# Attention values as the stationary operand, two heads in two column tiles, with the softmax division ahead of the transpose

## The chip, the core and the metric

The kernel runs on one core of one Trainium2 chip. A core has TensorE (PE in the profile, its weight loads PEld), VectorE (DVE), ScalarE (ACT), GpSimd (POOL), SyncE (SP), which issues the loads, and 16 DMA engines. Each engine takes its instructions in program order; they wait for one another on semaphores. The metric is the device time of one execution in microseconds (us).

## The reference

One hybrid decoder layer: 512 tokens, width 1024, fp32.

```python
z = x @ w_in                          # q_a,k_a,v_a | indexer | q_m,k_m,v_m,o_m | gates
# group A: 8 heads of 64, sparse causal attention; an indexer picks 128 keys per query
s = einsum('bqhd,bqkhd->bhqk', qb, k_sel) * 64 ** -0.5 - slopes * dist
prob = softmax(s, axis=-1)
y_a = einsum('bhqk,bqkhd->bqhd', prob, v_sel)
# group B: 4 heads of 128, mLSTM (conv, gates, scan over chunks) -> y_m
mix = concatenate([y_a, y_m], axis=-1) @ w_out
x = layer_norm(alpha * x + mix); x = layer_norm(alpha * x + hier_moe(x))
x = x + sigmoid(x @ w_g) * (p @ w_p)
```

The change concerns `softmax` and the product with the values in `y_a`, and the layout in which `y_a` reaches the product with `w_out`.

## The kernel before

**Stages.** Up to 60 us the input, the indexer and the first projections; to 100 us the choice of the keys on DVE (`top_keys`); from there to 297 us the four groups; to 320 us what is called the tail here; then the product with `w_out` and the norm (to 380), the routing (to 403), the experts (to 665) and the second half of the layer.

**The groups.** Group `grp` (0 to 3) has eight steps `j`. In each step PE runs one projection (`project`, 24 matmuls in a split form of fp32, L1507 to L1509): steps 0 to 3 with weights stationary, steps 4 to 7 with tokens stationary. Behind the projection of a step every engine runs its `work(grp, j)`: a piece of the attention (two heads) and of one mLSTM head. Attention of group g begins in step 6 of its own group and goes on through steps 0 to 3 of the next one: `attention(g, 0)` in step 6, `attention(g, 1)` in step 7, `attention(g, 2)` to `attention(g, 5)` in steps 0 to 3 of group g+1. For group 3 there is no next group: these four pieces make up the tail, with no projections between them.

**A unit.** Attention has eight units u per group: head u // 4 of the two, block b = u % 4 of 128 queries, which sees (b+1) x 128 keys. Two units are begun per piece. Each passes: `qk` on PE (L1587); `mask_scores` on DVE (L1034, L1039); `softmax` on ACT (L745: the exponential into `prob`, with the sum of the row); `turn` on PE (L1596: b+1 transposes into `turn_bank`); `copy_turned` on DVE (L1047: into `prob_t`); `pv` on PE (L1608: b+1 matmuls, the turned probabilities stationary, 64 columns of values moving, into 64 columns of `attn_bank`). A unit is turned one piece after its `qk` and multiplied with the values one piece after that. When all eight are done, `attn_out` on DVE (L1054, L1056) divides by the sums and writes rows of `y`. `turn` waits for `prob_t` of the unit before it (one `turn_bank`), and `copy_turned` for the `pv` two units earlier (two `prob_t`).

**What else stands in the steps.** In steps 0 to 3 ACT rounds the next weights to the high part (L680, and 3072 columns at once in step 1, L686), and POOL subtracts to get the low part (L543, L548). In step 2, behind the last two `copy_turned`, DVE runs `lstm_out` (L1116 to L1143) for the head before, in step 3 `attn_out`, `lstm_add` (L1067) and the convolution (L1088 to L1097), for which `lstm_qk` on PE in step 6 (L1628) waits.

**The tail.** `turn_y` (L1683) transposes each of the eight 128-column pieces of `y` on PE into `proj_bank`, in the order of `TURNS` (attention and mLSTM by turns); ACT rounds a piece to `a_hi` (L833), DVE subtracts to `a_lo` (L1186), PE multiplies with `w_out`, whose quarters ACT rounds (L824) and POOL splits (L586). The first of these products waits for seven pieces and the first quarter.

```python
mm = t_.matmul(o, prob_t[:, U % 2, s * P:(s + 1) * P], v_a[:, g % 2, s, hh * DA:(hh + 1) * DA],
               start=s == 0, stop=s == b)
```

Of the kernel before, what the change touches and what calls it, by code (L numbers as in the profile page):

```python
# [4 lines left out]
F32 = mybir.dt.float32  # L5
# [3 lines left out]
ALU = mybir.AluOpType  # L9
# [46 lines left out]
def hybrid_layer(nc, d, out, x1_dram, pair_dram):  # L56
    ctx = ExitStack()
    with ctx:
# [147 lines left out]
        y_flat = y[:, :, :].rearrange("p t c -> p (t c)")  # L206
        HD = DM // 2
# [51 lines left out]
        s_yinv, s_ya = sem("s_yinv"), sem("s_ya")  # L259
# [79 lines left out]
        TURNS = [0, 4, 1, 5, 2, 6, 3, 7]  # L339
        mine = res[:, :].rearrange("p (t c) -> p t c", t=NT)  # L340
# [43 lines left out]
        def _(sp):  # L384
# [23 lines left out]
            for q in range(4):  # L408
                sp.dma_start(raw[:, ORAW[q]:ORAW[q] + GW], d["w_out"][OUT_Q[q], :, :]).then_inc(s_quarter[q], 16)
# [7 lines left out]
            sp.wait_ge(s_yt, NK)  # L417
# [254 lines left out]
        def _(act):  # L672
# [15 lines left out]
            def evacuate(n):  # L688
# [20 lines left out]
                else:  # L709
                    t = j - TALL  # L710
                    if grp >= 2:
                        act.wait_ge(s_pv, 8 * (grp - 1))
# [25 lines left out]
            def softmax(g, u):  # L738
# [4 lines left out]
                if u == 0 and g >= 1:  # L743
                    act.wait_ge(s_yinv, g)
# [175 lines left out]
        def _(dve):  # L920
# [1035 lines left out]
```

## Time and profile before

| | us |
|---|---|
| three runs | 750.93, 751.52, 752.80 (median 751.52) |
| the profiled execution | 750.55 |
| its span | 748.8 |
| PE busy | 653.2 |
| DVE, POOL, ACT busy | 338.9, 208.8, 178.6 |

A timeline row has the start, the length, the engine, the line, the operation, output <- inputs and how often; in brackets the idle time of the engine ahead of it and who ended it. Matmuls are pipelined: what a matmul costs is the step from one start to the next, not its length. An fp32 matmul leaves two records. POOL's spans are rough.

### The profile page before, as it was taken

What the parts mean: (1) busy time and instruction counts of PE and PEld (TensorE: products, weight loads), DVE (VectorE), ACT (ScalarE), POOL (GpSimd) and SP (SyncE); (2) the same over time, 40 slices, a digit from 0 to 9 for tenths busy, and PEclk for the clock granted to TensorE, in tenths of its full rate; (3) what the DMA queues carried; (4) which work ended last, traced back from release to release, by engine and by line L of the source; (5) the groups of instructions that cost most, each with busy time, mean ns of one, the idle gap of its engine ahead of it and who ended that gap; (6) DMA issues with size and microseconds to landing.
All of it is one profiled execution on the core that took longest, in us unless ns stands there. A gap on an engine that the chain in (4) does not pass through costs nothing.

```text
span 748.8 us, 10018 instructions
## 1 busy us (share of the span) xinstructions
PE 653.2 (87%) x3782; PEld 456.1 (61%) x3782; DVE 338.9 (45%) x791; ACT 178.6 (24%) x344; POOL 208.8 (28%) x177
## 2 busy tenths in 40 slices
PE   4999649999999999899644999999999988866997
PEld 3768537787787788678532555555555544422776
DVE  3389995284265254654863211111112211148932
ACT  5264112422423313710120111111111111132230
POOL 7215400540451130450202233333333331112300
PEclk9959779999999999999875999999999999989899
DMA  6402300130130050029287688999999999957002
GB/s 242 170 1 85 140 1 0 57 141 1 56 113 1 1 224 1 2 95 397 104 347 311 232 325 296 405 416 415 413 414 415 415 416 415 414 196 285 1 35 78
DMA packets 30438, 151.21 MB, mean 202 GB/s; under 512 B 7308, under 2 KB 7564, under 8 KB 16432
## 3 DMA queue, kind: packets, MB, share of 16 engines
q1 hardware_dynamic: 23984, 142.08, 48.0%
q0 software_dynamic: 6400, 8.42, 3.1%
q8 instruction: 32, 0.52, 0.3%
q14 instruction: 22, 0.18, 0.1%
HBM read 148.36 MB, written 14.68 MB: 218 GB/s over the span
## 4 chain that ended last, share of the span: by engine, by line
PE 56%; DVE 12%; DMA 6%; SPq 5%; issue 3%; ACT 1%; POOL 0%; DVEq 0%; POOLq 0%; ACTq 0%
PE bank L1798 15%; PE bank L1813 8%; PE bank L1507 7%; PE bank L1509 7%; PE bank L1508 7%; SPq L422 5%; DMA raw<-in_w_exp_dram 4%; PE bank L1587 3%; PE bank L1788 2%; PE bank L1596 2%; PE bank L1608 2%; DVE res L1482 1%; DVE res L1207 1%; DVE res L1092 1%; PE bank L1637 1%
## 5 line engine op out<-in xcount | busy, mean ns | idle before, releaser
L1437 DVE COPY rows_x<-bank 128x128 f32<-128x128 f32 x40 | 11.7, 292 | 194.9 <-issue 101.3
L1507 PE MATMUL bank<-w_hi,a_hi 128*128 128x384 f32 (+1 forms) x256 | 95.7, 374 | 3.2 <-DVE w_lo L1491 1.7
L1508 PE MATMUL bank<-w_lo,a_hi 128*128 128x384 f32 (+1 forms) x256 | 94.0, 367 | 0.0
L1509 PE MATMUL bank<-w_hi,a_lo 128*128 128x384 f32 (+1 forms) x256 | 93.9, 367 | 0.0
L633 POOL DMA_INDIRECT pair_dram<-rows_x,row_put x40 | 40.5, 1013 | 166.7 <-ACT rows_x L872 166.7
L1507 PE MATMUL bank<-a_hi,w_hi 128*128 128x512 f32 (+1 forms) x176 | 70.9, 403 | 11.3 <-POOL w_lo L543 9.9
L543 POOL TENSOR_TENSOR w_lo<-raw,w_hi 128x1024 fp32r<-128x1024 f32 x19 | 45.2, 2386 | 120.8 <-ACT w_hi L680 120.7
L1798 PE MATMUL bank<-raw,rows_x 128*64 128x256 f32 x544 | 65.4, 392 | 7.0 <-DMA raw<-in_w_exp_dram 5.4
L1508 PE MATMUL bank<-a_lo,w_hi 128*128 128x512 f32 (+1 forms) x176 | 68.9, 391 | 0.0
L1509 PE MATMUL bank<-a_hi,w_lo 128*128 128x512 f32 (+1 forms) x176 | 68.7, 390 | 0.0
L1798 PEld LDWEIGHTS bank<-raw,rows_x 128*64 128x64 f32 x544 | 40.2, 141 | 36.3 <-issue 14.6
L1798 PE MATMUL bank<-slots,rows_x 128*64 128x256 f32 x512 | 58.5, 380 | 3.2 <-DMA slots<-in_w_exp_dram 3.2
L1507 PEld LDWEIGHTS bank<-w_hi,a_hi 128*128 128x128 f32 x256 | 49.1, 192 | 14.3 <-issue 5.1
L1798 PEld LDWEIGHTS bank<-slots,rows_x 128*64 128x64 f32 x512 | 36.8, 137 | 29.4 <-issue 12.0
L627 POOL DMA_INDIRECT y<-x_dram,row_got x40 | 41.2, 1030 | 46.3 <-DVE row_put L1373 24.5
L1509 PEld LDWEIGHTS bank<-w_hi,a_lo 128*128 128x128 f32 x256 | 49.1, 192 | 5.2
L1508 PEld LDWEIGHTS bank<-w_lo,a_hi 128*128 128x128 f32 x256 | 49.1, 192 | 4.8
L867 ACT ACTIVATE pa<-bank 128x128 f32<-128x128 f32 x40 | 11.1, 277 | 147.3 <-PE bank L1798 147.3
L872 ACT ACTIVATE rows_x<-bank 128x512 f32<-128x512 f32 x40 | 23.9, 597 | 91.3 <-PE bank L1813 91.3
L1507 PEld LDWEIGHTS bank<-a_hi,w_hi 128*128 128x128 f32 (+1 forms) x176 | 33.2, 189 | 18.2 <-POOL w_lo L543 9.9
L1509 PEld LDWEIGHTS bank<-a_hi,w_lo 128*128 128x128 f32 (+1 forms) x176 | 33.1, 188 | 7.1
L1508 PEld LDWEIGHTS bank<-a_lo,w_hi 128*128 128x128 f32 (+1 forms) x176 | 33.3, 189 | 6.3
(238 smaller groups left out, 1016.6 us busy)
## 6 DMA issues: line engine op xcount, KB each, us to landing
raw<-in_w_exp_dram SPq DMA_DIRECT2D x42, 1024.0 KB
slots<-in_w_exp_dram SPq DMA_DIRECT2D x36, 1024.0 KB
rows_x<-in_w_exp_dram SPq DMA_DIRECT2D x12, 1024.0 KB
raw<-in_w_in_dram SPq DMA_DIRECT2D x19, 512.0 KB, 3.8
raw<-in_w_wide_dram SPq DMA_DIRECT2D x4, 1536.0 KB, 6.6
y<-in_w_exp_dram SPq DMA_DIRECT2D x6, 1024.0 KB
raw<-in_w_out_dram SPq DMA_DIRECT2D x4, 1024.0 KB, 7.8
raw<-pair_dram SPq DMA_DIRECT2D x4, 1024.0 KB, 8.7
```

Of the source, the lines that this page charges most:

```text
L422: sp.dma_start(pieces[s][q], src).then_inc(s_ew[s][q], 16)
L543: g.tensor_tensor(ring(w_lo, i), raw[:, r * PW:(r + 1) * PW], ring(w_hi, i).bitcast(F32), ALU.subtract).then_inc(s_wlo, 1)
L627: g.indirect_dma_start(out=x_got[s], out_offset=None, in_=x1_halves, in_offset=bass.IndirectOffsetOnAxis(ap=row_got[:, c:c + 1], axis=0), ...
L633: g.indirect_dma_start(out=pair_halves, out_offset=bass.IndirectOffsetOnAxis(ap=row_put[:, c:c + 1], axis=0), in_=y_out[s], in_offset=None ...
L872: a.activation(y_out[s], bank[4 + s % 2][:, :], ACT.Copy).then_inc(s_outa, 1)
L1507: t_.matmul(o, lh, rh, start=first, stop=False)
L1508: t_.matmul(o, lh, rl, start=False, stop=False)
L1509: return t_.matmul(o, ll, rh, start=False, stop=last)
L1587: t_.matmul(score_bank[U % 2][:, 0:(b + 1) * P], q_t[rows, g % 2, b * P:(b + 1) * P], k_t[rows, g % 2, 0:(b + 1) * P], start=True, stop=Tr ...
L1596: mm = t_.transpose(turn_bank[:, s * P:(s + 1) * P], prob[:, U % 2, s * P:(s + 1) * P], ident[:, :])
L1798: mm = t_.matmul(gu_bank[par][f * SEATS:(f + 1) * SEATS, 0:2 * P], xt[par][:, at_:at_ + SEATS], expert_rows(s, q)[:, c, f * 2 * P:(f + 1) ...
L1813: mm = t_.matmul(bank[4 + par][half * SEATS:(half + 1) * SEATS, :], ht[:, f * SEATS:(f + 1) * SEATS], expert_rows(s, 2)[:, 2 * half + f, : ...
```

## The change

1. `normalise` (DVE, new): ahead of the piece's masks, one reciprocal of the two sums and one multiply in place for each of the two units of the piece before. `turn` waits for it, no longer for `softmax`.
2. `pv(g, b)` multiplies both heads of a block: the values are stationary (128 x 64 each), the turned probabilities move (128 columns), and the two heads write partitions 0 to 63 and 64 to 127 of the same 128 columns of `attn_bank`. All four run in the last two pieces. The first head's turned blocks are kept in a buffer of their own (`prob_t0`).
3. `attn_out` is a plain copy: `attn_bank` now holds channels by tokens. The attention half of `y` is stored so (`y_a`), and its four `turn_y` go; ACT and DVE read `y_a` in place of `proj_bank`.
4. The fourth quarter of `w_out`, which lands where `prob_t0` lies, waits for the last `pv`; the router's weights wait for the four `turn_y` left.

```diff
+        prob_t0 = scratch[:, 5120:6400]
+        y_a = y_flat[:, 0:NG * SEQ].rearrange("p (k t) -> p k t", k=NG)
+        def y_columns(k):
+            return y_a[:, k, :] if k < NG else proj_bank[k % 2][:, :]
...
+                if q == 3:
+                    sp.wait_ge(s_pv, NT * NG)
...
+            def normalise(g, j):
+                hh, b = 2 * j // NT, 2 * j % NT
+                dve.wait_ge(s_exp, 8 * g + 2 * j + 2)
+                v.reciprocal(row_inv[:, b:b + 2, hh:hh + 1], row_sum[:, b:b + 2, hh:hh + 1]).then_inc(s_yinv, 1)
+                dve.wait_ge(s_yinv, 4 * g + j + 1)
+                for e in range(2):
+                    part = prob[:, e, 0:(b + e + 1) * P]
+                    v.tensor_scalar(part, part, row_inv[:, b + e, hh:hh + 1], None, ALU.mult).then_inc(s_norm, 1)
...
             def attn_out(g):
-                dve.wait_ge(s_pv, 8 * (g + 1))
...
-                v.reciprocal(row_inv, row_sum).then_inc(s_yinv, 1)
...
-                v.tensor_tensor(y[:, :, g * P:(g + 1) * P].rearrange("p t (h c) -> p t h c", h=2),
...
+                dve.wait_ge(s_pv, NT * (g + 1))
+                v.tensor_copy(y_a[:, g, :], attn_bank[:, :]).then_inc(s_ya, 1)
...
             def attention(g, j):
+                if 1 <= j <= 4:
+                    normalise(g, j - 1)
...
-                    v.tensor_tensor(a_lo[:, k, :], proj_bank[i % 2][:, :], a_hi[:, k, :].bitcast(F32),
+                    v.tensor_tensor(a_lo[:, k, :], y_columns(k), a_hi[:, k, :].bitcast(F32),
...
-                pe.wait_ge(s_exp, U + 1)
+                pe.wait_ge(s_norm, U + 1)
...
-            def pv(g, u):
+            def pv(g, b):
+                pe.wait_ge(s_probt, 8 * g + NT + b + 1)
...
                 for s in range(b + 1):
-                    mm = t_.matmul(o, prob_t[:, U % 2, s * P:(s + 1) * P], v_a[:, g % 2, s, hh * DA:(hh + 1) * DA],
-                                   start=s == 0, stop=s == b)
+                    for hh in range(2):
+                        rows = slice(hh * DA, (hh + 1) * DA)
+                        mm = t_.matmul(attn_bank[rows, b * P:(b + 1) * P], v_a[:, g % 2, s, rows],
+                                       turned(hh * NT + b)[:, s * P:(s + 1) * P], start=s == 0, stop=s == b)
...
-                    if 2 <= j <= 5:
-                        pv(g, 2 * j - 4 + e)
+                    if 4 <= j <= 5:
+                        pv(g, 2 * j - 8 + e)
```

DVE in steps 1 and 2 of a group, before (L1047 is `copy_turned`, L1116 the start of `lstm_out`):

```order
L1047 COPY raw<-bank4 128x256 [waits s_pv,s_turn]
L1047 COPY raw<-bank4 128x384 [waits s_pv,s_turn]
L1047 COPY raw<-bank4 128x512 [waits s_pv,s_turn]
L1116 SCALAR_TENSOR_TENSOR small<-pa 128x4 [waits s_pow,s_hid]
L1119 TENSOR_TENSOR small<-small,em_col 128x4 [waits s_post]
```

The same place in the changed kernel (L1064 and L1068 are `normalise`, L1078 is `copy_turned`, L1140 the start of `lstm_out`):

```order
L1078 COPY raw<-bank4 128x256 [waits s_pv,s_turn]
L1064 RECIPROCAL small<-small 128x2 [waits s_exp]
L1068 TENSOR_SCALAR raw<-raw,small 128x384 [waits s_yinv]
L1068 TENSOR_SCALAR raw<-raw,small 128x512
L1078 COPY raw<-bank4 128x384 [waits s_pv,s_turn]
L1078 COPY raw<-bank4 128x512 [waits s_pv,s_turn]
L1140 SCALAR_TENSOR_TENSOR small<-pa 128x4 [waits s_pow,s_hid]
```

A reciprocal and two multiplies, which wait for the exponentials, stand ahead of the last two copies.

DVE in the tail, from the copies of the second piece to the start of `lstm_out`, before (L1186 makes `a_lo`, L1054 and L1056 are `attn_out`):

```order
L1047 COPY raw<-bank4 128x256 [waits s_pv,s_turn]
L1186 TENSOR_TENSOR a_lo<-bank0,a_hi 128x512 [waits s_yhi]
L1186 TENSOR_TENSOR a_lo<-bank1,a_hi 128x512 [waits s_yhi]
L1047 COPY raw<-bank4 128x384 [waits s_pv,s_turn]
L1047 COPY raw<-bank4 128x512 [waits s_pv,s_turn]
L1186 TENSOR_TENSOR a_lo<-bank0,a_hi 128x512 [waits s_yhi]
L1186 TENSOR_TENSOR a_lo<-bank1,a_hi 128x512 [waits s_yhi]
L1054 RECIPROCAL small<-small 128x8 [waits s_ya,s_exp,s_pv]
L1056 TENSOR_TENSOR y<-bank5,small 128x4x128 [waits s_yinv]
L1186 TENSOR_TENSOR a_lo<-bank0,a_hi 128x512 [waits s_yhi]
```

The same place in the changed kernel (L1212 makes `a_lo`, L1082 is `attn_out`):

```order
L1078 COPY raw<-bank4 128x256 [waits s_pv,s_turn]
L1212 TENSOR_TENSOR a_lo<-y,a_hi 128x512 [waits s_yhi]
L1212 TENSOR_TENSOR a_lo<-bank1,a_hi 128x512 [waits s_yhi]
L1064 RECIPROCAL small<-small 128x2 [waits s_exp]
L1068 TENSOR_SCALAR raw<-raw,small 128x384 [waits s_yinv]
L1068 TENSOR_SCALAR raw<-raw,small 128x512
L1078 COPY raw<-bank4 128x384 [waits s_pv,s_turn]
L1078 COPY raw<-bank4 128x512 [waits s_pv,s_turn]
L1212 TENSOR_TENSOR a_lo<-y,a_hi 128x512 [waits s_yhi]
L1212 TENSOR_TENSOR a_lo<-bank0,a_hi 128x512 [waits s_yhi]
L1082 COPY y<-bank5 128x512 [waits s_pv]
L1212 TENSOR_TENSOR a_lo<-y,a_hi 128x512 [waits s_yhi]
```

The multiplies stand behind two subtractions of the piece before, and every second subtraction reads `y` in place of a bank.

PE in step 2 of a group, behind the projection, before (L1596 is `turn`, L1608 `pv`):

```order
L1596 MATMUL bank4<-ident,raw 128x128 [waits s_probt,s_exp]
L1596 MATMUL bank4<-ident,raw 128x128 x2
L1608 MATMUL bank5<-pa,raw 128x64 [waits s_probt]
L1596 MATMUL bank4<-ident,raw 128x128 [waits s_probt,s_exp]
L1596 MATMUL bank4<-ident,raw 128x128 x3
L1608 MATMUL bank5<-pa,raw 128x64 [waits s_probt]
L1608 MATMUL bank5<-pa,raw 128x64
```

The same place in the changed kernel (L1622 is `turn`, L1635 `pv`):

```order
L1622 MATMUL bank4<-ident,raw 128x128 [waits s_probt,s_norm]
L1622 MATMUL bank4<-ident,raw 128x128 x2
L1635 MATMUL bank5<-raw,pa 64x128 [waits s_ya,s_evac,s_probt]
L1635 MATMUL bank5<-raw,pa 64x128
L1622 MATMUL bank4<-ident,raw 128x128 [waits s_probt,s_norm]
L1622 MATMUL bank4<-ident,raw 128x128 x3
L1635 MATMUL bank5<-raw,pa 64x128 [waits s_probt]
L1635 MATMUL bank5<-raw,pa 64x128 x3
```

The transposes wait for the multiplies, and twice as many value matmuls of half the stationary width stand here; those of steps 0 and 1 are gone.

## Rows read from the trace of the kernel before

**Rows 1.** The page, part 4: the chain that ended last, by engine

```profile
PE 56%; DVE 12%; DMA 6%; SPq 5%; issue 3%; ACT 1%; POOL 0%; DVEq 0%; POOLq 0%; ACTq 0%
```

**Rows 2.** Timeline of PE, group 2, steps 1 to 6, without projections

```profile
198.59 0.91 PE L1587 MATMUL bank<-pa 64*128 64x384 f32 x2
...
199.60 0.78 PE L1608 MATMUL bank<-pa,raw 128*128 128x64 f32 x6
...
201.64 1.00 PE L1608 MATMUL bank<-pa,raw 128*128 128x64 f32 x8
...
208.02 0.49 PE L1596 MATMUL bank<-ident,raw 128*128 128x128 f32 x3
...
209.49 0.63 PE L1596 MATMUL bank<-ident,raw 128*128 128x128 f32 x4 [0.81 <-DVE raw L1047]
209.96 0.56 PE L1608 MATMUL bank<-pa,raw 128*128 128x64 f32 x4
215.90 1.67 PE L1608 MATMUL bank<-pa,raw 128*128 128x64 f32 x14
...
231.82 1.77 PE L1628 MATMUL bank<-pa 128*128 128x512 f32 x4 [0.50 <-DVE pa L1097]
```

**Rows 3.** Timeline of PE in the expert stage: matmuls in two column tiles

```profile
430.88 3.62 PE L1798 MATMUL bank<-slots,rows_x 128*64 128x256 f32 x32
434.43 0.33 PE L1805 MATMUL bank<-ident,pa 128*128 128x128 f32 x1
```

**Rows 4.** Timeline of DVE, 169 to 400 us

```profile
211.22 1.03 DVE L1116 SCALAR_TENSOR_TENSOR small<-pa 128x4 f32<-128x4 f32 x1
...
216.06 1.11 DVE L1135 TENSOR_SCALAR pa<-pa,small 128x128 f32<-128x128 f32 x4 [1.13 <-POOL small L566]
...
323.92 5.39 DVE L1135 TENSOR_SCALAR pa<-pa,small 128x128 f32<-128x128 f32 x4 [1.13 <-POOL small L566]
```

**Rows 5.** Timeline of POOL, 110 to 330 us

```profile
202.97 6.80 POOL L548 TENSOR_TENSOR w_lo<-raw,w_hi 128x3072 fp32r<-128x3072 f32 x1 [0.28 <-ACT w_hi L686]
209.84 2.40 POOL L543 TENSOR_TENSOR w_lo<-raw,w_hi 128x1024 fp32r<-128x1024 f32 x1
...
261.46 6.81 POOL L548 TENSOR_TENSOR w_lo<-raw,w_hi 128x3072 fp32r<-128x3072 f32 x1 [9.90 <-ACT w_hi L686]
...
309.19 4.55 POOL L586 TENSOR_TENSOR w_lo<-raw,w_hi 128x2048 fp32r<-128x2048 f32 x1 [23.12 <-ACT w_hi L824]
314.04 4.54 POOL L586 TENSOR_TENSOR w_lo<-raw,w_hi 128x2048 fp32r<-128x2048 f32 x1 [0.31 <-ACT w_hi L824]
...
323.85 4.60 POOL L586 TENSOR_TENSOR w_lo<-raw,w_hi 128x2048 fp32r<-128x2048 f32 x1
```

**Rows 6.** Timeline of ACT: the last exponentials of a group

```profile
203.32 0.63 ACT L745 ACTIVATE raw<-raw,small 128x384 f32<-128x384 f32 x1
...
203.92 0.73 ACT L745 ACTIVATE raw<-raw,small 128x512 f32<-128x512 f32 x1
```

**Rows 7.** Timeline of PE in the tail

```profile
311.32 0.49 PE L1596 MATMUL bank<-ident,raw 128*128 128x128 f32 x3
...
314.47 1.04 PE L1683 MATMUL bank<-ident,y 128*128 128x128 f32 x8
```

**Rows 8.** Timeline of PE: the first product with `w_out`

```profile
320.11 0.50 PE L1507 MATMUL bank<-w_hi,a_hi 128*128 128x512 f32 x1 [1.41 <-DVE a_lo L1186]
```

**Rows 9.** Timeline of ACT in the tail: rounding of `y` and of `w_out`

```profile
306.22 1.08 ACT L833 ACTIVATE a_hi<-bank 128x512 fp32r<-128x512 f32 x2 [0.17 <-PE bank L1683]
...
311.08 1.08 ACT L833 ACTIVATE a_hi<-bank 128x512 fp32r<-128x512 f32 x2
```

**Rows 10.** Timeline of PE: the same four matmuls after idle time and without

```profile
110.56 3.19 PE L1628 MATMUL bank<-pa 128*128 128x512 f32 x4 [10.97 <-DVE pa L1097]
...
290.57 1.67 PE L1628 MATMUL bank<-pa 128*128 128x512 f32 x4
```

**Rows 11.** Windows of PE: busy time (records), then the granted clock as a share

```profile
110.00:114.60 4.60, 4.04 (x9) 0.63 0.00 0
```

More of the change, by code:

```diff
@@ L330, in hybrid_layer, with turned @@
         TB_FIXED, TB_REST, TB_BLOCK = 9, 8, 9
+        def turned(u):
+            hh, b = u // NT, u % NT
+            return prob_t[:, b % 2, 0:(b + 1) * P] if hh else prob_t0[:, MO[b]:MO[b] + (b + 1) * P]
         def group(m, q):
@@ L416, in _ @@
             sp.dma_start(r_bias, d["r_bias"].partition_broadcast(P)).then_inc(s_rb, 16)
-            sp.wait_ge(s_yt, NK)
+            sp.wait_ge(s_yt, HM)
             sp.dma_start(wr_raw, d["w_router"]).then_inc(s_wr, 16)
@@ L711, in evacuate @@
                     if grp >= 2:
-                        act.wait_ge(s_pv, 8 * (grp - 1))
+                        act.wait_ge(s_pv, NT * (grp - 1))
                         act.wait_ge(s_mnum, grp - 1)
@@ L831, in _ @@
                         round_out(3)
-                    act.wait_ge(s_yt, i + 1)
-                    a.activation(a_hi[:, TURNS[i], :], proj_bank[i % 2][:, :], ACT.Copy).then_inc(s_yhi, 1)
+                    k = TURNS[i]
+                    if k < NG:
+                        act.wait_ge(s_proj, NSTEP)
+                        act.wait_ge(s_ya, k + 1)
+                    else:
+                        act.wait_ge(s_yt, j + 1)
+                    a.activation(a_hi[:, k, :], y_columns(k), ACT.Copy).then_inc(s_yhi, 1)
                 if j < 3:
@@ L1141, in lstm_out @@
                 assert n[0] == POST * (h + 1), n
-                v.scalar_tensor_tensor(out=y[:, :, (4 + h) * P:(5 + h) * P], in0=o_m[:, h % 2, :, :], scalar=1.0,
+                v.scalar_tensor_tensor(out=y_m[:, :, h * P:(h + 1) * P], in0=o_m[:, h % 2, :, :], scalar=1.0,
                                        in1=hid, op0=ALU.add, op1=ALU.mult).then_inc(s_ym, 1)
             def attention(g, j):
+                if 1 <= j <= 4:
+                    normalise(g, j - 1)
                 for e in range(2):
@@ L1676, in _, with turn_y @@
             pe.wait_ge(s_evac, NSTEP)
-            def turn_y(i):
-                k = TURNS[i]
-                pe.wait_ge(*((s_ya, k + 1) if k < 4 else (s_ym, k - 3)))
-                if i >= 2:
-                    pe.wait_ge(s_ylo, i - 1)
+            def turn_y(h):
+                pe.wait_ge(s_ym, h + 1)
+                if h >= 2:
+                    pe.wait_ge(s_ylo, 2 * h - 2)
                 for t in range(NT):
-                    mm = t_.transpose(proj_bank[i % 2][:, t * P:(t + 1) * P], y[:, t, k * P:(k + 1) * P], ident[:, :])
+                    mm = t_.transpose(y_columns(NG + h)[:, t * P:(t + 1) * P], y_m[:, t, h * P:(h + 1) * P], ident[:, :])
                 mm.then_inc(s_yt, 1)
@@ L1687, in _ @@
                 work(NG, j)
-                turn_y(2 * j)
                 if j < 3:
-                    turn_y(2 * j + 1)
+                    turn_y(j)
             def token_major(q, t, place):
@@ L1711, in _ @@
             token_major(2, 2, 1)
-            turn_y(7)
+            turn_y(3)
             token_major(2, 3, 1)
```

26 lines of the change are left out of this document (10 added, 16 removed).

## The prediction

> **What bounds the kernel now.** Read in this order: the page's chain, the timeline of PE through one change of groups, then those of DVE, POOL and ACT in the same stretch. The chain is 56% PE [rows 1]. In the groups PE goes from one matmul to the next; what it waits for there are short waits, 0.81 us for a `copy_turned` in step 2 and 0.50 us for the convolution in step 6 [rows 2]. So a microsecond of PE taken away in steps 7, 0 and 1 is a microsecond gained, up to what DVE allows. The tail is a hand-to-hand of PE, DVE and ACT, and ends at 320.11 where PE waits 1.41 us for the last `a_lo` [rows 8]. Behind it, routing and experts begin where this stage ends, so what is gained or lost before 320 us I carry to the end one to one. The sum is made against the profiled execution, 750.55 us; the median of the three runs, 751.52, lies 1.0 above it. A measurement of this kernel can tell 0.3% (2.25 us) from no change.
>
> **The change part by part.** Times are in the clock of before, middle change of groups, with `qk` of step 1 held at 198.59.
>
> *Value matmuls.* Before, four records of `pv` last 0.56, six 0.78, eight 1.00: 0.11 us for each further one [rows 2]. After, as many records of 128 columns and half the stationary width. The nearest row is the experts' L1798, also two column tiles: 32 records of 256 columns in 3.55 us, 0.11 each [rows 3], while a full-width transpose record of 128 columns takes (209.96 - 209.49) / 4 = 0.12 [rows 2]. Twice the columns at the same price: the two tiles run at once. So a record of 128 columns costs between 0.055 (half of L1798) and 0.11 (no less than L1798's); I take 0.055, since L1798 has the same form. Steps 0 and 1 lose 6 and 14 records: -0.6 and -1.5 us. Steps 2 and 3 get 12 + 28 records at 0.055, 2.2 us, where 6 + 14 at 0.11 stood, 2.2 (the 14 of step 3 from 215.90, 1.67 [rows 2]): nothing, but +2.2 at the upper end.
>
> At the change from L1798 to the full-width L1805 the 3.55 us leave at most 0.14 over 32 x 0.107 [rows 3]; six such changes per group arise, up to 0.6 us, and I take 0.3 in all. The Trainium skill (TensorEngine Tiling (Array Packing), Tiling Modes) says that a change of tiling mode drains the engine. By it each of the six pays and the sum would be 0.3 per group higher; by the row less than that is left.
>
> *The multiplies, step 7.* They run behind `lstm_weight` on DVE, and the first `turn` of a group waits for a reciprocal and a multiply; a 128-column DVE operation of this form takes 1.11 / 4 = 0.28 [rows 4]. PE covers part with `qk`; +0.2 per group. For 384 and 512 columns no row of the form exists; from 0.28 to four times that, I take 0.4 each.
>
> *The multiplies, step 2: the term that decides.* Rows 4 and 5 lie side by side. At 323.92 DVE's L1135, a tensor_scalar from SBUF to SBUF in place as the new multiply is, took 5.39 for four; at 216.06 it took 1.11. POOL's L586 had begun at 323.85 and ended at 328.45; 323.92 + 5.39 = 329.31, which is 328.45 plus less than the four's own time. At 211.22 a four-column operation with two SBUF inputs took 1.03 and ended with POOL's L543 (209.84 + 2.40 = 212.24). So such DVE operations stand still until POOL's running TENSOR_TENSOR has ended. The copies and masks, which read PSUM, stand in the same stretches and don't.
> The multiplies of units 6 and 7 wait for the last exponential, which ends at 203.92 + 0.73 = 204.65 [rows 6]; with the reciprocal they are ready at about 204.9. POOL's 6.80 us L548 began at 202.97 and ends at 209.77 [rows 5]: ACT rounds that piece ahead of these exponentials, so POOL is always first. Held for 4.9 us, the first multiply is done at 210.2 and `turn` starts at 210.25, against 208.02 [rows 2]. PE has its projection done at 208.02 - 1.5 = 206.5 and waits 3.75 us. From `turn` to the next projection: +0.2 (four records and a mode change ahead of the copy). Thus +2.45 there; the 0.50 us wait of step 6 [rows 2], where DVE is late and not PE, takes up some of it (0 to 0.5; I take 0.35): +2.1. With -0.6 (step 0) and +0.2 (step 7) a change of groups costs **+1.7**.
> The third change has POOL's piece from 261.46 to 268.27 [rows 5], which ends 10.2 us behind its `qk` of step 1 (at 258.03) in place of 11.2, and no wait in step 6: 2.45 - 0.95 - 0.6 + 0.2 = **+1.1**. Three changes: 2 x 1.7 + 1.1 = **+4.5**. The lower end for each, were nothing held, is -1.6 (below).
> The multiply has one scalar where L1135 has two; that it is held like L1135 is taken from the nearest row. The Trainium skill (SBUF — State Buffer, Who interferes with whom) states a rule under which it might go free: a DVE operation with at most one SBUF input, outside the two-port modes, doesn't contend with GpSimd, while in such a mode the first to issue keeps the shared ports for the whole instruction. The multiply has one SBUF input. By the free half of that rule the sum is the first rival's, 746.8; by the row of L1135, which has one tensor input too and stood still, it is 762.5.
>
> *The tail.* Four `turn_y` go: eight transposes last 1.04 [rows 7], so 2.1 us of PE for sixteen, and 20 records of `pv` in its first two pieces. But these lie beside other work: ACT's chain of exponential, rounding of `y` and of `w_out` stays. Walked from step 7: the first rounding of `y` starts at 305.9 for 306.22 [rows 9]; POOL's first L586 runs from 308.9 to 313.45 for 309.19 to 313.74 [rows 5]. The multiplies of units 4 and 5 now stand behind two subtractions, and are issued at 308.1 and 308.35, just ahead of it. The next subtraction has two SBUF inputs (`y_a`, `a_hi`), is ready at 312.1 and is held to 313.45; it, the one behind and a reciprocal end at 315.0. POOL's second L586 begins when ACT has rounded the second quarter, 2.96 us after `y`'s second rounding [rows 5, 9], which starts at 311.4: 314.4 to 318.95. So the last two multiplies are issued 0.6 us too late and wait until 318.95. `turn` at 319.45 for 311.32 [rows 7]: +8.1. From there to the first product with `w_out` before: 320.11 - 311.32 = 8.8. After: `turn` 0.35, `pv` 0.3, copy 0.65, `turn` 0.5, `pv` 0.6, copy 0.8, last `pv` 1.25 (behind `turn_y` and its neighbour), `attn_out` 0.8, rounding 0.85 (ACT still has the third quarter), subtraction 0.8: 6.9. Sum: 8.1 - 1.9 = **+6.2**.
> PE then has idled 9 us, from about 310.4, behind the second `turn_y`. After 10.97 us without work four L1628 took 3.19 for 1.67, at a mean granted clock of 0.63, part at 1.2 GHz [rows 10, 11]. Between 0 and 1.6 us (the work on the path behind `turn` once more); I take **+1.2**. For the 3.75 us waits of the changes I take no fall of the clock; at 1.5 us each that is the upper end.
> The fourth quarter of `w_out` now loads at about 324 us, 13 us ahead of its rounding; the router's weights as before: 0.
>
> Sum: 4.5 + 6.2 + 1.2 = +11.9; 750.55 + 11.9 = **762.5 us**.
>
> **The rivals.**
> *The multiplies aren't held* (the form with one operation and one scalar goes past POOL, unlike L1135's two). Place: step 2 of groups 1 to 3. It decides from the point where the first multiply ends by 207.5 rather than 210.2: then the 1.5 us of step 1 stay gained. Price per change: -1.5 - 0.6 + 0.2 + 0.3 = -1.6; the tail still has the multiplies behind two subtractions in DVE's order, +1. 3 x -1.6 + 1 = -3.8: 746.8 us, faster. For it: no row has exactly this form; against it: L1135 is the nearest there is.
> *The last multiplies slip in.* The 0.6 us in the tail is a difference of long sums. If the multiply is issued before POOL's second piece, `turn` starts at 315.4, 4.0 earlier, and the idle time is 5 us: 762.5 - 4.0 - 1.0 = 757.5.
> *POOL goes twice.* At 209.84 the next L543 stands ready 0.07 us behind L548 [rows 5]. If it takes its turn before the waiting multiply, each of the first two changes costs 2.4 more: 767.3. Against it: DVE has waited longer.
> *The column tiles don't overlap.* Records at 0.11: +2.2 in steps 2 and 3 of four groups, 771. L1798 speaks against it.
>
> **How the numbers follow.** Forecast 0.55; multiplies not held 0.17; slip in 0.15; POOL twice 0.10; no overlap 0.03. Predicted is the forecast's 762.5, whose own range is 759 to 766. The range must reach to the cases at 757.5 and 767.3, and takes in a fall of the clock in one change and a tail 3 us cheaper: 754 to 769, which leaves out 746.8 and 771, 0.20. Faster by over 0.3%: 0.13 (most of the 0.17); within: 0.07 (the rest, and a slip-in with a cheap step 2); slower: 0.80.
>
> **What would show it.** In DVE's rows: the first multiply of step 2 with some 5 us, ending with POOL's L548; in PE's waits: `turn` waiting for them 3.75, 3.75 and 2.8 us, and 8 to 9 in the tail; `pv` records in pairs of equal start. Wrong would be: multiplies of 0.4 us under a running L548; a gap of PE in step 0 or 1; or a stage behind 320 us that takes up the shift.

## The result and the profile after

The changed kernel takes 773.44 us (median of six runs, 772.3 to 774.37) against 753.48 for the kernel before, beside it on the same chips: a ratio of 1.0269, 95% interval 1.0244 to 1.0293. Forecast were 762.5 us, 754 to 769. The sign was right, the size was not: the forecast added up +11.9 us, and the medians lie 20.0 apart. The two profiled spans, 748.8 and 772.6 us, lie 23.8 apart, because the profiled execution of before took 750.55, less than each of its six runs, and that of the changed kernel 774.37, the most of its six.

The page of the changed kernel: its head, the first lines of part 1, the granted clock of part 2, and the chain, which answers to [rows 1].

```profile
span 772.6 us, 10022 instructions
...
PE 664.2 (86%) x3766; PEld 455.7 (59%) x3766; DVE 362.8 (47%) x835; ACT 178.3 (23%) x344; POOL 208.2 (27%) x177
...
PEclk9959779989979989969986799999999999989899
...
PE 60%; DVE 11%; DMA 6%; SPq 3%; issue 3%; ACT 2%; ACTq 0%; POOLq 0%; DVEq 0%
PE bank L1823 15%; PE bank L1533 8%; PE bank L1838 8%; PE bank L1534 8%; PE bank L1535 8%; DMA raw<-in_w_exp_dram 4%; DVE raw L1068 3%; SPq L436 2%; PE bank L1813 2%; PE bank L1613 2%; PE bank L1622 2%; PE bank L1635 2%; DVE res L1508 1%; DVE res L1233 1%; PE bank L1664 1%
```

The granted clock of the kernel before, for comparison:

```profile
PEclk9959779999999999999875999999999999989899
```

New on the chain is DVE's L1068, the multiply of `normalise`, with 3%. And PE is busy for 11 us longer (664.2 against 653.2), although it has no more to multiply: waiting alone doesn't do that, a lower clock does. The row of tenths shows where: counted from 0, slices of 19.3 us, an 8, a 7 and an 8 in slices 8, 11 and 14, which are the three changes of groups, and a 6 in slice 17, the tail. Before the change all four are a 9.

Where the time goes is read best between marks that every kernel has. I take the start of the row of three `turn` records of unit 2 in each group (before: 131.11, 190.59, 250.04, 303.19 us; after: 133.67, 198.63, 263.55, 320.48), the first product with `w_out` (320.11; 342.35) and the end of the span. Each column is the length of a stretch minus the same stretch of the kernel before (131.11, 59.48, 59.45, 53.15, 16.92 and 428.68 us), and each row comes from one profiled execution. A "change" is the stretch from one group's mark to the next one's.

| kernel | to the first mark | change 1 | change 2 | change 3 | tail | behind it | median us | ratio to before |
|---|---|---|---|---|---|---|---|---|
| after | +2.6 | +5.5 | +5.5 | +3.8 | +5.0 | +1.6 | 773.44 | 1.0269 |
| POOL waits | +1.3 | +5.7 | +4.9 | -1.4 | +9.5 | +1.1 | 772.40 | 1.0233 |
| PE filled | +1.2 | +2.7 | +2.7 | +1.3 | +8.5 | +2.9 | 769.94 | 1.0203 |
| no multiplies | -0.2 | -1.0 | -1.0 | -1.5 | +2.6 | +1.3 | 750.81 | 0.9965 |
| multiplies alone | +1.4 | +5.3 | +5.4 | +2.9 | +5.9 | +1.0 | 773.87 | 1.0270 |
| POOL short | +1.9 | -2.2 | -2.2 | -1.4 | +4.8 | +1.5 | 753.25 | 0.9994 |
| ACT multiplies | +0.7 | -0.8 | -0.8 | -1.3 | +4.8 | +1.6 | 755.14 | 1.0022 |
| tail order | +0.8 | +5.1 | +5.2 | +3.7 | +5.0 | -0.8 | 771.99 | 1.0253 |
| ACT, tail order | +2.5 | -0.9 | -0.8 | -1.3 | +4.9 | +0.7 | 756.44 | 1.0029 |
| ACT, POOL late | +0.7 | -2.2 | -2.2 | -1.3 | +9.8 | +0.0 | 754.18 | 0.9985 |
| ACT, POOL late, tail 2 | +2.7 | -2.2 | -2.1 | -1.3 | +1.2 | +1.3 | 750.16 | 0.9920 |
| before, POOL late | -0.1 | -0.8 | -0.8 | +0.0 | 0.0 | +0.9 | 751.75 | 0.9976 |

The columns "to the first mark" and "behind it" are not to be read to the microsecond. Nine of these kernels run the same instructions up to the first mark, and stand at +0.7 to +2.7 there; behind the tail the rows go from -0.8 to +2.9.

The forecast had +4.5 for the three changes together; they cost 14.7. Here is the second, as [rows 2, 5] show it of before. First PE's timeline.

```profile
213.62 0.39 PE L1535 MATMUL bank<-a_hi,w_lo 128*128 128x512 f32 x1
217.36 0.90 PE L1622 MATMUL bank<-ident,raw 128*128 128x128 f32 x3 [3.35 <-DVE raw L1068]
218.19 0.70 PE L1635 MATMUL bank<-raw,pa 128*64 128x128 f32 x4
220.40 1.08 PE L1622 MATMUL bank<-ident,raw 128*128 128x128 f32 x4 [1.52 <-DVE raw L1078]
221.42 1.12 PE L1635 MATMUL bank<-raw,pa 128*64 128x128 f32 x8
222.47 0.80 PE L1533 MATMUL bank<-a_hi,w_hi 128*128 128x512 f32 x1
223.06 0.63 PE L1534 MATMUL bank<-a_lo,w_hi 128*128 128x512 f32 x1
...
226.70 0.40 PE L1534 MATMUL bank<-a_lo,w_hi 128*128 128x512 f32 x1
...
230.00 1.75 PE L1635 MATMUL bank<-raw,pa 128*64 128x128 f32 x28
```

The timelines of DVE, then its two multiplies one by one, and of POOL in the same stretch:

```profile
212.13 0.17 DVE L1064 RECIPROCAL small<-small 128x2 f32<-128x2 f32 x1 [2.69 <-ACT raw L759]
212.33 7.46 DVE L1068 TENSOR_SCALAR raw<-raw,small 128x384 f32<-128x384 f32 x2
219.71 0.55 DVE L1078 COPY raw<-bank 128x384 f32<-128x384 f32 x1
```

```profile
212.33 4.98 DVE L1068 TENSOR_SCALAR raw<-raw,small 128x384 f32<-128x384 f32 x1
...
217.23 2.56 DVE L1068 TENSOR_SCALAR raw<-raw,small 128x512 f32<-128x512 f32 x1
```

```profile
207.67 2.40 POOL L557 TENSOR_TENSOR w_lo<-raw,w_hi 128x1024 fp32r<-128x1024 f32 x1 [7.51 <-ACT w_hi L694]
210.34 6.75 POOL L562 TENSOR_TENSOR w_lo<-raw,w_hi 128x3072 fp32r<-128x3072 f32 x1 [0.27 <-ACT w_hi L700]
217.05 2.46 POOL L557 TENSOR_TENSOR w_lo<-raw,w_hi 128x1024 fp32r<-128x1024 f32 x1
```

Three things are to be seen. Of the 7.46 us of the two multiplies the first has 4.98: it is issued under POOL's L562 and ends with it, at 217.31 against 217.09. The second has 2.56 and ends 0.3 us behind POOL's next piece, L557, which had begun at 217.05. Behind the second multiply stands the copy of unit 6 (219.71), for which the second `turn` waits 1.52 us instead of 0.81. And from 217.36 on everything on PE is slow: a transpose comes every 0.21 us and a matmul of 512 columns every 0.43, up to 226.5, and then every 0.23 us as before. The windows say the same of the clock.

```profile
core 0: us, PE busy (x) PEld busy (x) DVE busy (x) ACT busy (x) POOL busy (x), PEclk, DMA share, GB/s
...
188.00:217.30 29.30, 25.84 (x117) 18.64 (x117) 14.32 (x38) 11.84 (x21) 11.71 (x4) 0.98 0.11 37
217.30:223.00 5.70, 4.12 (x20) 2.74 (x21) 3.30 (x4) 0.00 (x0) 2.21 (x1) 0.50 0.84 303
223.00:253.00 30.00, 30.00 (x163) 25.84 (x162) 17.26 (x44) 7.41 (x21) 5.16 (x6) 0.94 0.04 14
...
325.00:343.00 18.00, 11.65 (x62) 7.50 (x63) 9.46 (x26) 9.20 (x14) 9.04 (x2) 0.61 0.10 30
```

A granted clock of 0.50 is 1.2 GHz; before the change the same stage (199 to 215 us) had 1.00, 2.4 GHz. It falls behind 3.35 us without work here, and it falls in the tail, where it is 0.61 in the mean.

The tail, by its rows of PE (they answer to [rows 7, 8]), DVE and POOL:

```profile
325.39 0.47 PE L1622 MATMUL bank<-ident,raw 128*128 128x128 f32 x1 [1.72 <-DVE raw L1068]
...
332.24 0.90 PE L1622 MATMUL bank<-ident,raw 128*128 128x128 f32 x3 [2.90 <-DVE raw L1068]
...
342.35 0.69 PE L1533 MATMUL bank<-w_hi,a_hi 128*128 128x512 f32 x1 [2.24 <-DVE a_lo L1212]
```

```profile
331.58 0.15 DVE L1064 RECIPROCAL small<-small 128x2 f32<-128x2 f32 x1
331.76 0.82 DVE L1068 TENSOR_SCALAR raw<-raw,small 128x384 f32<-128x384 f32 x2
```

```profile
332.55 4.51 POOL L600 TENSOR_TENSOR w_lo<-raw,w_hi 128x2048 fp32r<-128x2048 f32 x1 [2.04 <-ACT w_hi L838]
```

The last two multiplies go 0.79 us ahead of POOL's second piece and are not held; PE waits 2.90 us for them and not 8 to 9.

### The profile page after: what moved, and what is told of

The parts are those of the page before. It is cut to its first block, busy times and chain, and to the rows that moved or that the text cites. A ratio compares the mean times of both kernels' runs of the same rounds, so it can differ in the third digit from the quotient of the medians.

```text
span 772.6 us, 10022 instructions
## 1 busy us (share of the span) xinstructions
PE 664.2 (86%) x3766; PEld 455.7 (59%) x3766; DVE 362.8 (47%) x835; ACT 178.3 (23%) x344; POOL 208.2 (27%) x177
## 4 chain that ended last, share of the span: by engine, by line
PE 60%; DVE 11%; DMA 6%; SPq 3%; issue 3%; ACT 2%; ACTq 0%; POOLq 0%; DVEq 0%
PE bank L1823 15%; PE bank L1533 8%; PE bank L1838 8%; PE bank L1534 8%; PE bank L1535 8%; DMA raw<-in_w_exp_dram 4%; DVE raw L1068 3%; SPq L436 2%; PE bank L1813 2%; PE bank L1613 2%; PE bank L1622 2%; PE bank L1635 2%; DVE res L1508 1%; DVE res L1233 1%; PE bank L1664 1%
## 5 line engine op out<-in xcount | busy, mean ns | idle before, releaser
L1533 PE MATMUL bank<-a_hi,w_hi 128*128 128x512 f32 (+1 forms) x176 | 73.7, 419 | 11.3 <-POOL w_lo L557 9.9
L557 POOL TENSOR_TENSOR w_lo<-raw,w_hi 128x1024 fp32r<-128x1024 f32 x19 | 45.2, 2386 | 126.6 <-ACT w_hi L694 126.6
L1534 PE MATMUL bank<-a_lo,w_hi 128*128 128x512 f32 (+1 forms) x176 | 71.8, 408 | 0.0
L1535 PE MATMUL bank<-a_hi,w_lo 128*128 128x512 f32 (+1 forms) x176 | 71.2, 405 | 0.0
L1533 PEld LDWEIGHTS bank<-a_hi,w_hi 128*128 128x128 f32 (+1 forms) x176 | 35.1, 200 | 19.8 <-POOL w_lo L557 9.9
L1535 PEld LDWEIGHTS bank<-a_hi,w_lo 128*128 128x128 f32 (+1 forms) x176 | 34.8, 198 | 7.6
```

What stands on the lines that cost most here:

```text
L557: g.tensor_tensor(ring(w_lo, i), raw[:, r * PW:(r + 1) * PW], ring(w_hi, i).bitcast(F32), ALU.subtract).then_inc(s_wlo, 1)
L1533: t_.matmul(o, lh, rh, start=first, stop=False)
L1534: t_.matmul(o, lh, rl, start=False, stop=False)
L1535: return t_.matmul(o, ll, rh, start=False, stop=last)
```

## The experiments

**What is lost: the hold, the clock, or the new form?** The first four runs.

*POOL waits.* In POOL's program, ahead of the wide subtraction of groups 1 to 3:

```diff
                 if grp is not None and j == 1:
+                    if grp:
+                        pool.wait_ge(s_norm, 8 * grp)
                     split_wide(grp)
```

> The changed kernel with one wait more: POOL starts its 6.8 us split_wide of a group only when all multiplies of the group before are done. Theory (POOL holds the multiplies of step 2, and the waits of 3.35, 3.35 and 2.42 us that follow bring TensorE's clock to 1.2 GHz for 10.2, 10.2 and 6.8 us): both go at all three changes, so a change of groups, which cost 5.45 us at the second, gains about 1.7 instead, as the rival 'not held' had it. 772.6 - 2 x 7.1 - 5.4 = 753 us of span, some 754 measured; multiplies of 0.4 us and a granted clock of 1.00 from 145 to 290 us. Rival A (the loss lies in the value matmuls' new form and its changes of tiling, or in the multiplies' own time): above 766. Rival B (the clock falls at the changes whatever POOL does): the waits of PE go and the half-speed stretches stay, about 763.

Measured: 772.40 us (ratio 1.0233, 1.0188 to 1.0278). Step 2 did what the theory said, and the time did not. DVE's timeline at the first change, and PE's first matmul of step 6 behind it:

```profile
146.13 0.81 DVE L1070 TENSOR_SCALAR raw<-raw,small 128x384 f32<-128x384 f32 x2
...
151.28 2.54 DVE L1142 SCALAR_TENSOR_TENSOR small<-pa 128x4 f32<-128x4 f32 x1
153.85 2.32 DVE L1145 TENSOR_TENSOR small<-small,em_col 128x4 f32<-128x4 f32 x1
```

```profile
175.34 2.08 PE L1657 MATMUL bank<-pa 128*128 128x512 f32 x2 [3.71 <-DVE pa L1123]
```

Both multiplies take 0.81 us, and PE has its old wait of 0.82 in step 2. But POOL's 6.77 us piece, now at 147.03, and the L557 behind it hold operations of `lstm_out`, four columns wide, for 2.54 and 2.32 us. The convolution is that much later, `lstm_qk` of step 6 waits 3.71 us where it waited 0.56 before, and the clock falls there. The hold has moved from one SBUF to SBUF operation to the next. Only at the third change, where no piece of POOL follows and DVE has time, is the gain kept (-1.4). My theory of the place was right; that the loss would end with it was wrong.

*PE filled.* On PE, ahead of the two `turn` of step 2, transposes of the identity that nobody reads:

```diff
+                    if j == 4 and g < NG - 1:
+                        fill(g, ((28, 28, 20) if e == 0 else (10, 10, 3))[g])
                     if 1 <= j <= 4:
                         turn(g, 2 * j - 2 + e)
```

> The changed kernel with transposes of no use (28, 28 and 20 of the identity into a free score bank, then 10, 10 and 3) where PE waits in step 2 for the two multiplies; nothing else moves. It measures the price of the clock alone: the waits of the multiplies stay, PE isn't idle in them. Theory: no stretch at 1.2 GHz at the three changes, which saves, from the second turn to the end of the next projection, 9.60 us against 6.41 of before less 0.1 of new records, so 3.1, 3.1 and about 2.4: 773.4 - 8.6 = 765 us. Rival (the slow clock there is covered by DVE or comes from something else): 773, or later by what the transposes overrun.

Measured: 769.94 us (1.0203, 1.0151 to 1.0255). PE's timeline at the first change (L1628 are the added transposes), and the window around it:

```profile
151.10 0.55 PE L1622 MATMUL bank<-ident,raw 128*128 128x128 f32 x3 [0.34 <-DVE raw L1068]
...
154.16 0.63 PE L1622 MATMUL bank<-ident,raw 128*128 128x128 f32 x4 [0.90 <-DVE raw L1078]
...
155.65 0.39 PE L1534 MATMUL bank<-a_lo,w_hi 128*128 128x512 f32 x1
```

```profile
145.00:160.00 15.00, 13.76 (x90) 11.29 (x90) 11.38 (x18) 2.34 (x6) 9.26 (x3) 1.00 0.47 171
```

The multiplies are held as before (7.5 us), PE is not idle, and the clock stays at 2.4 GHz. That takes 2.8, 2.8 and 2.5 us from the three changes (5.5 - 2.7 and so on), 8.0 together, where I had expected 8.6. The total gained only 3.5, because in this run the tail went the other way: of its last two multiplies only the first went ahead of POOL's second piece (322.41 against 322.50), the second was held, and the tail cost 8.5 instead of 5.0. So the clock's price at the changes is shown stage by stage, in one trace, and not by the total.

*No multiplies.* `normalise` is not called and `turn` waits for `s_exp`; the division is left out.

> The changed kernel without reciprocals and multiplies (the division by the sums is left out altogether); turn waits for the exponentials as before the change. It measures the swap of the stationary side alone. Theory: steps 0 and 1 give 2.06 us per change, no wait comes in step 2, the tail is shorter by transposes that lie beside other work: per change -1.8, tail 0 to -2, so 5 to 7 us faster than before: some 746 us. Rival A (column tiles or changes of tiling cost as much as the records save): 753 or above.

Measured: 750.81 us (0.9965, 0.9945 to 0.9986). The swap alone gains 1.0, 1.0 and 1.5 us at the changes, not 1.8: what PE saves in steps 0 and 1 comes back as a wait of 1.05 us in step 6, for DVE's convolution. Column tiles are no loss. But the tail costs 2.6 here without any multiply: a subtraction that reads `y_a` takes 2.77 us (at 307.31) under POOL's first piece of `w_out`, and PE then waits 3.65 us for the copy behind it.

*Multiplies alone.* The kernel before with `normalise` and a plain copy in `attn_out`, `pv` as it was.

> The kernel before with the reciprocals and multiplies alone: probabilities divided ahead of the transpose, value matmuls in the old form, attn_out a plain copy. Theory: POOL holds the multiplies as in the changed kernel, but PE has 2.06 us more to do in steps 0 and 1, so it waits about 1.3 us for the first multiply instead of 3.35 and the clock stays at 2.4 GHz there: each change costs 1.3 + 0.7 + 0.2, three of them 6, the tail 3 to 5: 762 to 765 us. Rival (the clock falls here too): 3.1, 3.1 and 2.4 more, 772.

Measured: 773.87 us (1.0270, 1.0237 to 1.0304): the rival, and the whole loss without the swap. PE's timeline at the first change:

```profile
151.95 0.55 PE L1601 MATMUL bank<-ident,raw 128*128 128x128 f32 x3 [1.85 <-DVE raw L1049]
...
155.00 1.09 PE L1601 MATMUL bank<-ident,raw 128*128 128x128 f32 x4 [2.33 <-DVE raw L1056]
...
157.16 0.63 PE L1513 MATMUL bank<-a_lo,w_hi 128*128 128x512 f32 x1
```

PE arrives 2 us later, so it waits 1.85 and not 3.35 us; POOL sets when `turn` starts, in both kernels. What the swap saves ahead of that point is spent waiting. And the clock falls here too: behind the wait of 1.85 us it is still up (three transposes in 0.55 us at 151.95), behind the next, of 2.33 us, it is down (four in 1.09 at 155.00, for 0.63 at full clock).

**Is POOL the whole cause, and where can the work go?**

*POOL short.* The subtraction of L562 does 8 of its 3072 columns in groups 1 to 3; the low part of those weights is left out.

```diff
-                g.tensor_tensor(wide(w_lo), wide_raw, wide(w_hi).bitcast(F32), ALU.subtract).then_inc(s_widelo, 1)
+                n = 8 if grp else 3072
+                g.tensor_tensor(wide(w_lo)[:, 0:n], wide_raw[:, 0:n], wide(w_hi).bitcast(F32)[:, 0:n],
+                                ALU.subtract).then_inc(s_widelo, 1)
```

> The changed kernel, in which POOL's wide subtraction of groups 1 to 3 does 8 of its 3072 columns (so the low part of those weights is left out, some 6.7 us of POOL a group); DVE, PE and ACT do the changed kernel's work. Theory (POOL's lock is the whole cause at the changes of groups): multiplies of 0.4 us, no wait of PE in step 2, none of the later DVE operations late, a granted clock of 1.00 there: changes of -0.7 to -1.5 each, total 753 to 757 us with the tail as it is. Rival (the multiplies' own 1 us of DVE and the value matmuls' form cost what is lost): above 763.

Measured: 753.25 us (0.9994, 0.9972 to 1.0017). The changes gain 2.2, 2.2 and 1.4 us with multiplies, swap and column tiles all in place. DVE's rows at the second change:

```profile
204.02 0.81 DVE L1070 TENSOR_SCALAR raw<-raw,small 128x384 f32<-128x384 f32 x2
...
213.56 1.12 DVE L1161 TENSOR_SCALAR pa<-pa,small 128x128 f32<-128x128 f32 x4 [1.13 <-POOL small L582]
```

Against the changed kernel this one POOL instruction is worth 7.7, 7.6 and 5.1 us: 20.4. This is more than the 14.7 that were lost, because what the swap saves, and most of what POOL held before the change, now counts as well. By *PE filled* 8.0 of it are the clock's; that the other 12.4 are the waits' is a difference, not a measurement.

*ACT multiplies.* DVE keeps the reciprocal; the two multiplies of step 2 go to ACT for groups 0 to 2.

```diff
                     softmax(g, 2 * j + 1)
+                if j == 3 and g < NG - 1:
+                    act.wait_ge(s_yinv, 4 * g + 4)
+                    for e in range(2):
+                        part = prob[:, e, 0:(3 + e) * P]
+                        a.activation(part, part, ACT.Identity, scale=row_inv[:, 2 + e, 1:2]).then_inc(s_norm, 1)
```

> The changed kernel with the two multiplies of step 2 (units 6 and 7 of groups 0 to 2) on ACT; POOL, DVE's other work and the tail are as in the changed kernel. Theory (POOL's lock on DVE's SBUF to SBUF operations is the cause, and here nothing of DVE is pushed behind POOL's 6.8 us): the changes of groups go as without multiplies (-1.0, -1.0, -1.5 in that run) with 0.3 each for step 7, the tail keeps its 5 to 8.5 and 1.3 behind it: 754 to 757 us. Rival (the loss moves on, as it did when POOL was made to wait: to the lstm chain of DVE and step 6): 763 or above.

Measured: 755.14 us (1.0022, 0.9998 to 1.0046), as expected. PE waits 0.85 us in step 2, and POOL has not moved. What DVE still loses to POOL in the second change are rows of `lstm_out`:

```profile
209.38 2.00 DVE L1145 SCALAR_TENSOR_TENSOR small<-pa 128x4 f32<-128x4 f32 x1
...
215.18 3.26 DVE L1164 TENSOR_SCALAR pa<-pa,small 128x128 f32<-128x128 f32 x4 [1.13 <-POOL small L580]
```

Before the change the same two pieces of POOL cost less: the first of these rows took 1.03 us and the second 1.11 [rows 4], and L1143 behind them 2.74 for 0.69.

**The tail.**

*Tail order.* In the changed kernel, DVE's order behind the groups, and a wait of POOL for the last multiply ahead of `split_out(0)` (several statements are joined to a line here):

```diff
+            pool.wait_ge(s_norm, 8 * NG)
             split_out(0)
...
+            work(NG, 0); normalise(NG - 1, 2); y_low(0); y_low(1)
+            work(NG, 1); normalise(NG - 1, 3); work(NG, 2)
+            for i in range(2, 6): y_low(i)
+            work(NG, 3); y_low(6); lstm_out(NG - 1); y_low(7)
```

(`y_low(i)` is the wait and the `a_lo` subtraction of piece i; `attention(3, j)` no longer calls `normalise` for j = 3 and 4.)

> The changed kernel with another order in the tail alone: on DVE the last two pairs of multiplies go ahead of the a_lo subtractions that they stood behind, four subtractions go behind the last two copies, and POOL starts its first split_out when the last multiply is done. Theory (the 4.97 us that the changed kernel loses from the first turn of group 3 to the first product with w_out come from multiplies behind subtractions and from the slow clock behind those waits): the stretch takes no longer than before the change, so 5 to 7 us go: 767 us. Rival (ACT's chain of exponentials and roundings sets the tail): 771 or above.

Measured: 771.99 us (1.0253, 1.0208 to 1.0298): the tail still costs 5.0. PE waits less for the multiplies (1.50 us) and then 6.03 us for an `a_lo`, as one subtraction takes 5.04 us (at 330.99) under POOL's second piece.

*ACT, tail order.* Both edits.

> Both edits together: the multiplies of units 6 and 7 of groups 0 to 2 on ACT, and the other order of the tail. Theory: the two gains add up, 754 to 757 less 5 to 8: 747 to 751 us, below the kernel before (753). Rival: either edit's loss moves on and it stays above 757.

Measured: 756.44 us (1.0029, 1.0004 to 1.0054), no gain over ACT alone. DVE's row says why, and PE's what it cost:

```profile
315.83 4.78 DVE L1213 TENSOR_TENSOR a_lo<-y,a_hi 128x512 fp32r<-128x512 f32 x1
```

```profile
324.51 0.80 PE L1548 MATMUL bank<-w_hi,a_hi 128*128 128x512 f32 x1 [5.60 <-DVE a_lo L1213]
```

Since the change, a subtraction of an attention piece reads `y_a` from SBUF and not a PSUM bank. With `a_hi` it has two SBUF inputs, and POOL's second `split_out` holds it. Once more the hold moved on.

*ACT, POOL late.* As ACT multiplies, and in groups 1 and 2 POOL's pieces of steps 2 and 3 run behind `mask_decay` and the convolution:

```diff
                     mask_decay(grp)
+                    if 0 < grp < NG - 1:
+                        pool.wait_ge(s_conv, 2 * grp + 2)
+                        split(piece_at(n - 2) + RING)
+                        split(piece_at(n - 1) + RING)
```

> The kernel with the multiplies of step 2 on ACT, and two of POOL's 2.4 us subtractions of groups 1 and 2 (the rounded weights' low parts of steps 2 and 3) moved behind the convolution of step 4, where DVE has no operation from SBUF to SBUF. In the run with ACT alone they held DVE's L1145 (2.00 us) and L1164 (3.26 us for four), and PE waited 1.04 us in step 6. Theory (those holds set step 6): changes of -2.1, -2.1 and -1.3 as in the run with a short POOL piece, against -0.8, -0.8 and -1.3: some 2.7 us below the run with ACT alone, 752 us. Rival (step 6 is set by DVE's own work): no change, 755.

Measured: 754.18 us (0.9985, 0.9959 to 1.0011). The changes are as expected to 0.1 us (-2.2, -2.2, -1.3), and PE has no wait in step 6. But this run's tail cost 9.8 us. DVE's multiplies in it, POOL's piece and PE's wait:

```profile
309.52 4.76 DVE L1078 TENSOR_SCALAR raw<-raw,small 128x384 f32<-128x384 f32 x2
```

```profile
309.17 4.50 POOL L605 TENSOR_TENSOR w_lo<-raw,w_hi 128x2048 fp32r<-128x2048 f32 x1 [0.91 <-ACT w_hi L848]
```

```profile
313.94 0.90 PE L1632 MATMUL bank<-ident,raw 128*128 128x128 f32 x3 [8.62 <-DVE raw L1078]
```

This is the tail as it was forecast: the multiplies 0.35 us behind POOL's second piece, and 8.62 us of waiting.

*ACT, POOL late, tail 2.* The same with the other order of the tail, where `split_out(1)` also waits for `s_ylo` = 7, seven subtractions.

> The same, with the other order in the tail, where POOL's second split_out also waits until seven of the eight a_lo subtractions are done (in the last order tried it held one of them for 4.78 us, and PE waited 5.60). Theory: the first product with w_out then follows the first turn of group 3 within 1 to 2 us of the time before the change instead of 5: 3 to 4 us below the run without it, 748 to 749 us, faster than the kernel before by 0.6%. Rival (the slow clock in the tail and ACT's chain eat it up): 752.

Measured: 750.16 us against 754.25 (0.9920, 0.9888 to 0.9952): the tail costs 1.2 and the kernel is faster than before. POOL's second piece now holds an operation that has time (L1155 of `lstm_out`, 4.55 us).

*Before, POOL late.* The POOL edit alone, in the kernel before.

> The kernel before with POOL's two subtractions moved behind the convolution, as in the fastest run, and nothing else. It tells how much of that run's gain is POOL's order and how much the changed form. Theory (before, the hold of L1116 is 0.88 us at the first two changes, and PE waits 0.56 and 0.50 us in step 6): 1 us at most, 0.1%, no difference that can be measured. Rival (the order of POOL alone makes the gain): 750 to 751 us, 0.5% faster.

Measured: 751.75 us (0.9976, 0.9958 to 0.9994). POOL's order gives 0.8 us at two changes, and by the medians 1.65 us, where the run above gained 4.1. The rest belongs to the changed form together with the multiplies on ACT and the other order of the tail: at the three changes it is 1.3 to 1.4 us each (-2.2, -2.1, -1.3 against -0.8, -0.8, 0.0). No run has that tail in the kernel before.

## Why the prediction missed

**Value matmuls: right.** From the mark to the end of step 1's projection PE works 17.25 us before (190.59 to 208.02, less a wait of 0.18) and 15.38 after (198.63 to 217.36, less the wait of 3.35): -1.87, forecast -2.1. The 28 records of step 3 take 231.68 - 230.00 = 1.68 us, 0.060 each for 0.055; 1.67 before [rows 2]. They start in pairs, as forecast: two at 230.00, the next two 0.14 to 0.20 us later.

**Changes of tiling: a little too small.** Where POOL waits, the first `turn` of step 2 stands 2.83 us ahead of the next projection (147.66 to 150.49), 2.30 before: +0.53 where I had +0.2. How much of that is the changes of tiling, and how much the copy that now stands behind four value records in place of two, no run separates. The sentence of the Trainium skill that I weighed (TensorEngine Tiling (Array Packing), Tiling Modes), by which each change drains the engine and which made the sum 0.3 per group higher, comes nearer; a drain by itself was not measured.

**Step 7: right for three groups.** In group 1, +0.1 us: the first `turn` is 8.05 us later than before (188.84 for 180.79), and PE was 7.93 late ahead of it. In group 0, which the sum left out, PE waits 0.75 us for the first multiply. Behind that wait the same instructions went two ways: in the changed kernel and two others (*ACT, tail order* and *ACT, POOL late, tail 2*) the granted clock from 122 to 134 us was 0.86 and the first mark came 2.5 to 2.7 us later than before, in three more (*ACT multiplies*, *Tail order*, *ACT, POOL late*) it was 1.00 and the mark came 0.7 to 0.8 us later.

**The held multiply: right.** Forecast 4.9 us and an end with POOL's wide piece; 4.98, 4.98 and 4.99 measured. PE waits 3.35, 3.35 and 2.42 us for 3.75, 3.75 and 2.8. POOL short shows that this one instruction is the cause. The first rival falls with it: the multiply has one SBUF input and is held all the same. The Trainium skill (SBUF — State Buffer, Who interferes with whom) lists `tensor_scalar` among the operations that can enter a two-port mode and says that whichever issues first keeps the shared ports for the whole instruction; the trace agrees. The reciprocal of two columns, 0.17 us under the running L562, went free.

**The second multiply: the step that I had as a rival and placed wrongly.** "POOL goes twice" had POOL's next piece ahead of both multiplies. It went between them: the second took 2.57 us, and 0.47 at the third change, where no piece of POOL follows. With the clock held up, the three changes cost 2.7 + 2.7 + 1.3 = 6.7 for 4.5: 2.2 us, nearly all of it at the two changes where POOL's next piece follows.

**"For the 3.75 us waits of the changes I take no fall of the clock": the step that failed.** It fell at all three, for 8.0 us, as *PE filled* shows. I had even written the upper end, 1.5 us each; it is 2.5 to 2.8. The row I leaned on, [rows 10], showed a fall behind 10.97 us, and none in the trace of before showed that 3 us are safe.

**The tail: the rival came.** "The last multiplies slip in": the `turn` of unit 6 starts 3.6 us later than the group's mark alone would give (332.24 - 311.32 = 20.92, less the mark's 17.29), not 8.1. By its own geometry the tail would have cost 4.1 - 1.9 = 2.2 us; it cost 5.0, and the remaining 2.8 I put down, as an estimate, to what PE lost at 1.2 GHz between 325 and 343 us.

Which form comes hangs on less than a microsecond, and in these traces it goes with the clock. Six of them have this tail, and in all six the multiplies are issued 5.8 us after POOL's first piece of `w_out` begins. In three (the changed kernel, *POOL short*, *ACT multiplies*) the clock falls right behind PE's wait of 1.72 us: the transpose there lasts 0.47 us. With PE slow, ACT's last exponential and the rounding behind it come later, POOL's second piece begins 6.5 to 6.6 us after the first, and the tail costs 4.8 to 5.0. In the other three (*POOL waits*, *PE filled*, *ACT, POOL late*) that transpose lasts 0.33 us, as in this row of *ACT, POOL late*:

```profile
303.14 0.33 PE L1632 MATMUL bank<-ident,raw 128*128 128x128 f32 x1 [1.72 <-DVE raw L1078]
```

In these three the second piece begins after 5.4 to 5.9 us and holds both multiplies or the second, and the tail costs 8.5 to 9.8; PE waits 8.30 us in the first of them and 8.62 in the last. So the changed kernel's cheaper tail was luck: a fall of the clock that the forecast did not have made room for the multiplies.

**Behind 320 us: no loss of the change is shown.** The first products with `w_out` step by 0.43 us after the change and 0.24 before, and the stretch is 1.6 us longer. But of all thirteen traces only that of before runs the first 5 us of them at a granted clock of 1.00; the others have 0.59 to 0.66, also *before, POOL late*, whose tail the change does not touch.

The sum: 11.9 forecast; +8.0 clock at the changes, +2.2 the rest of the changes, -2.4 tail (5.0 for 7.4): 19.7, and 0.7 more for the wait in group 0: 20.4, where the medians lie 20.0 apart. The two profiled spans lie 23.8 apart; the 1.9 us more ahead of the first mark and the 1.6 behind the tail that are in them come and go between executions of the same instructions.

What stays open: why the clock falls behind the waits of 0.75 and 1.72 us in one execution and not in another; that it decides the tail's form was read from six traces and not tested; and how much of the tail's 5.0 us is the clock's was not measured by itself.

## What to carry to other kernels

An operation of DVE from SBUF to SBUF, put on the path of PE where POOL runs a long one, costs what is left of POOL's; two of them cost POOL's next one too. To make POOL wait only passes the hold to the next such operation of DVE: move the operation to ACT, or POOL's to a stretch where DVE reads PSUM or has time. And a wait of PE of 2 to 3 us is to be priced with the slow clock behind it, here 2.5 to 2.8 us at each change.

## What the runs showed of the hardware

When POOL's piece ended, one waiting operation of DVE and POOL's next piece both went (217.31 and 217.05), and the second operation of DVE waited for the whole of that piece: in these rows they take turns, and so do L1142 and L1145 with POOL's pieces in *POOL waits*. An operation of four columns is held as one of 384 is (L1142, 2.54 us; 0.15 in *ACT, POOL late*). PE's granted clock fell to 1.2 GHz behind waits of 2.42 and 3.35 us at the changes, while the wait of 3.35 us filled with transposes of no use left it at 1.00. Behind shorter waits the same instructions saw both: 1.72 us in the tail (down in three traces, up in three) and 0.75 us in group 0 (the same).
